# Loading the experts' third matrix in 16 KB pieces, with the first two products' columns taken at a stride of four

**Trace summary.** How to read it: one execution, slowest core, us unless ns; L and a number is a source line. 1 busy time by engine, 2 the same in 40 slices (tenths; PEclk the granted TensorE clock), 3 DMA queues, 4 the chain that set the end, 5 groups by cost and what they waited for, 6 DMA issues and landing times.

```text
span 1497.1 us, 25507 instructions
## 1 busy us (share of the span) xinstructions
PE 1311.2 (88%) x9120; PEld 991.5 (66%) x9121; DVE 612.3 (41%) x1125; ACT 447.5 (30%) x596; POOL 603.4 (40%) x273
## 2 busy tenths in 40 slices
PE   6799989999975998989819999999986869989985
PEld 3689989887964454445419899898876645545442
DVE  1181998522276101011173649982317461010114
ACT  0445424334411122122132543324333111221211
POOL 0699948566634000000053998558468040000000
PEclk9899999999997999999959999999998869999998
DMA  9775555657752999988165555466667428979991
GB/s 350 285 280 187 200 190 203 235 179 282 290 224 106 382 421 424 420 372 336 51 259 185 210 194 199 171 225 237 227 239 293 153 100 356 422 310 405 426 418 46
DMA packets 118015, 392.68 MB, mean 262 GB/s; under 512 B 4704, under 2 KB 4960, under 8 KB 108704
## 3 DMA queue, kind: packets, MB, share of 16 engines
q1 hardware_dynamic: 115936, 380.19, 66.6%
q0 software_dynamic: 1984, 11.27, 1.9%
HBM read 390.40 MB, written 1.05 MB: 261 GB/s over the span
## 4 chain that ended last, share of the span: by engine, by line
PE 65%; DVE 13%; issue 9%; DMA 7%; ACT 3%; SPq 2%; DVEq 1%; ACTq 0%
PE bank L1198 26%; PE bank L1357 14%; PE bank L1380 7%; DMA ring<-in_w 5%; PE bank L1195 5%; PE bank L1338 5%; PE bank L1171 3%; DVE bank L756 2%; DVE u_lo L829 1%; PE bank L1262 1%; PE bank L1161 1%; DVE shared L800 1%; ACT w_hi L563 1%; DMA ring<-in_w_o 1%; ACT shared L661 1%
## 5 line engine op out<-in xcount | busy, mean ns | idle before, releaser
L458 POOL TENSOR_TENSOR w_lo<-ring,w_hi 128x1024 fp32r<-128x1024 f32 x224 | 558.6, 2536 | 222.3 <-ACT w_hi L563 222.2
L1198 PE MATMUL bank<-u_hi,w_hi 128*128 128x256 f32 x1152 | 332.7, 289 | 31.0 <-DVE u_lo L829 30.0
L563 ACT ACTIVATE w_hi<-ring 128x1024 fp32r<-128x1024 f32 x224 | 226.5, 1053 | 439.0 <-DMA ring<-in_w_gate 149.0
L1198 PE MATMUL bank<-u_lo,w_hi 128*128 128x256 f32 x1152 | 329.9, 286 | 0.0
L1198 PE MATMUL bank<-u_hi,w_lo 128*128 128x256 f32 x1152 | 329.3, 286 | 0.0
L1357 PE MATMUL bank<-ring,shared 128*64 128x256 f32 x2240 | 251.3, 383 | 14.6 <-issue 14.6
L1198 PEld LDWEIGHTS bank<-u_hi,w_hi 128*128 128x128 f32 x1152 | 225.0, 195 | 43.0 <-issue 38.7
L1357 PEld LDWEIGHTS bank<-ring,shared 128*64 128x64 f32 x2240 | 162.5, 138 | 113.7 <-issue 38.6
L1198 PEld LDWEIGHTS bank<-u_lo,w_hi 128*128 128x128 f32 x1152 | 225.1, 195 | 0.6 <-issue 0.5
L1198 PEld LDWEIGHTS bank<-u_hi,w_lo 128*128 128x128 f32 x1152 | 225.1, 195 | 0.0
L756 DVE SCALAR_TENSOR_TENSOR bank<-shared,chan_sb,bank 128x256 f32<-128x256 f32 x464 | 183.0, 481 | 0.1
(11 more groups left out here) (205 smaller groups left out, 1564.4 us busy)
## 6 DMA issues: line engine op xcount, KB each, us to landing
ring<-in_w SPq DMA_DIRECT2D x96, 2048.0 KB, 13.0
ring<-in_w_ada SPq DMA_DIRECT2D x28, 2048.0 KB, 9.2
ring<-in_w_in SPq DMA_DIRECT2D x28, 2048.0 KB, 8.7
ring<-in_w_gate SPq DMA_DIRECT2D x12, 2048.0 KB, 8.6
ring<-in_w_branch SPq DMA_DIRECT2D x12, 2048.0 KB, 8.3
ring<-in_w_o SPq DMA_DIRECT2D x4, 2048.0 KB, 9.9
row_buf<-in_rows POOLq DMA_DIRECT2D x4, 1024.0 KB, 7.6
shared<-in_rows POOLq DMA_DIRECT2D x2, 1024.0 KB, 8.3
```

The source lines that it names most:

```text
L458: nc.gpsimd.tensor_tensor(w_lo[:, u % RAW, chunk(c), :], w_raw(u)[:, chunk(c), :], w_hi[:, m % 2, chunk(c), :], ALU.subtract).then_inc(w_l ...
L563: nc.scalar.activation(w_hi[:, m % 2, chunk(c), :], w_raw(u)[:, chunk(c), :], ACT.Copy).then_inc(w_hi_ready, 1)
L1198: ins = mm(banks[i][:, j * T:(j + 1) * T], w[:, k, at_m * P:(at_m + 1) * P], a[:, k, :], **flags)
```

**Timings so far.**

| what | before |
|---|---|
| median of 3 runs | 1505.1 us (1489.67 to 1510.45) |
| profiled execution, its own time | 1498.73 us |
| profiled execution, span | 1497.1 us |
| TensorE matmul, busy | 1311.2 us (88%) |
| DMA, mean rate over the span | 262 GB/s |
| L1357 matmuls, the first two products | 2240 records, 251.3 us busy |
| L1380 matmuls, the third product | 560 records, 127.9 us busy |
| loads of the experts' matrices | 96 of 2048 KB, median 13.0 us from issue to landing |

**Computes.**

```python
def expert_block(args):
    xb, e = args
    h = jax.nn.silu(xb @ w1[e]) * (xb @ w3[e])   # w1[e], w3[e]: 1024 x 512
    return h @ w2[e]                             # w2[e]: 512 x 1024
...
out_buf = lax.map(expert_block, (buf.reshape(n_blocks, MOE_BLOCK, d), block_e))
contrib = out_buf[dest] * gate_sorted[:, None]
out = jnp.zeros((n_tok, d), u.dtype).at[tok_sorted].add(contrib)
...
x = layer_norm(ALPHA * x + gate2 * h, ln2_g[l], ln2_b[l])
```

**Patch.** w2 is loaded so that partition p holds its rows 4p to 4p+3, in one contiguous 16 KB piece. The hidden units must then lie on the partitions in that same order. So the first two products no longer take columns 0 to 255 and 256 to 511, but for each half h two sets of 128 columns, every fourth one from column 2h and every fourth one from column 2h+1. The products' output is written to the same contiguous places. The transposes, the third product and everything behind are as before.

```diff
-        w2_v = w2.rearrange("l e (k p) n -> l e p k n", p=P)
+        w2_v = w2.rearrange("l e (p k) n -> l e p k n", p=P)
...
                         for s, ps, ready in ((s0, ps_h1, h1_ready), (s0 + 1, ps_h3, h3_ready)):
-                            w = slot(s)
+                            w = slot(s).rearrange("p k (f g) -> p k g f", g=KE)
                             for k in range(KD):
                                 for h in range(2):
-                                    ins = mm(ps[h * BLOCK:(h + 1) * BLOCK, 0:T], xe[:, k, :], w[:, k, h * T:(h + 1) * T],
-                                             start=(k == 0), stop=(k == KD - 1))
+                                    ins = mm(ps[h * BLOCK:(h + 1) * BLOCK, 0:T].rearrange("p (g f) -> p g f", g=2), xe[:, k, :],
+                                             w[:, k, 2 * h:2 * h + 2, :], start=(k == 0), stop=(k == KD - 1))
```

**Forecast.** The prediction took the expert stage as paced by TensorE's own time except seven load-paced pairs; from 1505 us it subtracted 6 us of faster loading, with the strided read free, giving 1499 us, range 1486 to 1600.

**After the run.** Slower: a run takes 16.7% more time than it did.

| what | before | after |
|---|---|---|
| median of five runs | 1495.47 us | 1744.84 us |
| range of the runs | 1489.67 to 1510.45 | 1728.26 to 1751.83 |
| ratio | | 1.1671, 95% interval 1.1616 to 1.1726 |
| L1357, the first two products, busy | 251.3 us | 511.2 us |

The account below looks back on a forecast made before the run.

Parts of the forecast that it names:

- I take it as free in the likeliest case: First two products in the expert stage: reading the moving operand with a 16-byte step adds no time, held with much doubt.
- a weight load with a step of 32 bytes: Nearest profile rows for a strided TensorE read: 328 ns against 188 adjacent, so a strided read can cost something.
- The other-side case of the prediction: First two products: strided stream at half rate, 35 blocks gain 6.9 us each, kernel about 1730 us; slower overall 0.38.
- The load's gain: Expert stage: third matrix loads in 4.8 us instead of 5.2, saving 0.8 us a pair, 6 us over seven pairs.
- the stretches of 400 GB/s: Expert-stage weight loading: about 5 us of each 15 us period, read as the third matrix; 426 GB/s or more otherwise.
- load-paced pair: Expert pair whose weights have not arrived: next pair starts 29.8 us later, against 27.3; seven counted, 16 us of waiting.
- The change acts in the expert stage alone: Only the stage where TensorE works through expert pairs while one queue refills six weight slots is affected.

**Why the prediction was wrong.**

**The main cause.** The time rose from 1495.47 to 1744.84 us because the first two products' moving operand (the one that streams through the array, here the experts' matrices) is read with a step of 16 bytes, which halves the rate of these matmuls. With the step alone, and the load as it was, a group of 64 records took 14.45 us in place of 6.93 and the kernel 1738.72 us. With the load alone the group stayed at 6.93 us and the kernel took 1496.11 us.

**The step that failed: "I take it as free in the likeliest case".** The prediction put the cost of the strided operand at nothing. It argued that fp32 products stream slowly, 108 ns for 256 columns with two halves of the array at once, so that a slower read might hide behind them. It doesn't: the term measured 7.53 us a block, 264 us over the 35 blocks. With each half of the array run through its eight steps before the other began, the strided group took 23.53 us and the adjacent one 11.40 us. Two halves at once took 14.46 and 6.93 us, the same factor of 2.1 both ways. These fp32 streams had no slack that a strided read could use.

**The row that pointed the right way.** The prediction named a weight load with a step of 32 bytes that took 328 ns against 188 for adjacent columns, and then put it aside since it was of another kind. It was the only strided read of TensorE that it had priced, and it said 1.7 times. With it as the base case, the forecast would have been slower. The ratio was not an effect of the clock: from 1219.5 to 1223 us, at a granted clock of 1.00, these loads took 317 to 337 ns. The other-side case of the prediction, a stream at half the rate, had the right mechanism and nearly the size: 6.9 us a block over 35 blocks, less 16 us of waiting swallowed, about 1730 us. The stated range ended at 1600 and so left that case out. Measured: 7.53 us a block, 264 us in all, and the two expert stages 244 us longer, so 20 us of waiting were swallowed. That 1730 lies as near as 15 us to the 1744.84 measured is in part luck, as the sum began at 1505 us and the median of five runs before is 1495.47.

**Which step costs.** A step of two elements, 8 bytes, took 7.28 us a group, 5% more than adjacent. Pairs of neighbouring columns at a pitch of 16 bytes, over the same columns that the change reads, took 7.28 us too. One element in every 16 bytes took 14.45. The Trainium skill says in "SBUF — State Buffer", Specifications, that SBUF has lines of 16 bytes and that full bandwidth needs at least two hits on a line. These three measurements agree with it, but for the 5%. The same page, under "Door 1: The DMA port swizzle", goes on to say that one may therefore stride up to 4 fp32 for free. Here a step of exactly 4 fp32 doubled the time of the matmuls, 14.46 us against 6.93, so for a step of four itself the measurement decides against that sentence. That the line is the reason is not shown by itself: steps of three and of more than four were not run, nor pairs that straddle two lines, and the mean distance between successive reads (4, 8, 8 and 16 bytes) orders the four cases in the same way.

**The load's gain: right mechanism, mis-sized.** The prediction read the stretches of 400 GB/s as the third matrix in its 4 KB rows. It put 0.8 us a pair of experts and 6 us in all on removing them, for the pairs that wait for their loads. With the load alone changed the rate stayed at 419 GB/s or above in the windows from 600 to 630 us. A load-paced pair fell from 29.8 to 29.35 us, 0.5 and not 0.8, and the two expert stages got 0.6 and 3.5 us shorter, 4 us in all in a single run. The prediction set the low stretches against 426 GB/s, but before the change each was followed by a window above that (383 and 401, then 459), so the mean only rose from 422 to 428. In the changed kernel even this is lost, since with a pair at 42.4 us TensorE no longer waits for a load at all.

**What held.** The change acts in the expert stage alone. The third product is the same (127.9 us busy before and after), and so are the blocks (35) and the bytes (392.68 MB).

**What to carry to other kernels.**

Before a load is made cheaper by handing its stride to a matmul, compare what each side can win. Here the load had about 4 us to give, and the operand that took the stride streams through TensorE for 6.9 us in each of 35 blocks. If a moving fp32 operand must be permuted, choose an order in which it reads two elements of each 16 bytes one after the other: in this kernel that cost 5% of the products' time, one element of each 16 bytes 109%. And where a profile has a single row for the kind of access that a change introduces, even on another instruction, take its ratio as the likeliest case and not as a mere warning: here it said 1.7, and 2.09 was measured.

**What the runs showed of the hardware.**

- The time of a strided fp32 matmul is not hidden by its own slow stream: 629 ns a record against 379 (medians), and a record every 451 ns in place of 216 where one stream runs alone.
- The order alone decides. The same 256 columns of the same 2 KB took 387 ns a record in neighbouring pairs and 629 ns in two sweeps with a step of four. A step of two took 387 ns as well.
- Running the two halves of the array at once is worth much here. With each half run through its eight steps in turn, and adjacent columns, the kernel took 1642.97 us beside 1503.62 us, and the group 11.40 us in place of 6.93. It is 11.40 and not twice 6.93 because four pairs of records still start together at each change of half. What lets them do so stays open.
- Loads with 16 KB to a partition kept 419 GB/s or more in 12 windows of 2.5 us. In the kernel before, the loads with four rows of 4 KB showed windows of 383 and 401, each such stretch followed by a higher one (459), and the mean rose by 1.5% only, from 422 to 428.
